# Row blocks 8 to 15 of a normalised input transposed by DMA in place of TensorE

## The edit

The transposes on TensorE and the copies on ScalarE are left out for row blocks 8 to 15 (those of blocks 2 and 3). In their place SP issues one transposing DMA for each, straight from `xsb` into `hT`; SP waits until the row block is normalised, and until the last projection that read this `hT` buffer has ended. The v projections of blocks 2 and 3 wait for these DMAs. VectorE, which used to wait for TensorE's transposes of two row blocks earlier before it wrote an `xsb` buffer again, waits for the DMA of two row blocks earlier (row blocks 10 to 15). SP issues the DMAs of row blocks 8 to 11 ahead of the stores of row blocks 4 to 7, and those of 12 to 15 ahead of the stores of 8 to 11.

```diff
-        HALVES = [(gs, h) for gs in range(4) for h in range(2)] + [16] + list(range(4, 16))
+        HALVES = [(gs, h) for gs in range(4) for h in range(2)] + [16] + list(range(4, 8))
...
+        m_flip = [sem(f"m_flip{i}") for i in range(2)]
...
+        def flipped(gs):
+
+            return m_flip[(gs + 1) % 2], 16 * ((gs - 8) // 2 + 1)
...
                     for gs in ([16] if b == S else range(4 * b, 4 * b + 4)):
+                        if 8 <= gs < 16:
+                            pe.wait_ge(*flipped(gs))
+                            continue
                         pe.wait_ge(a_ev.sem, a_ev.n(gs))
...
                     for kind in ("c", "za", "b"):
                         project(b, kind, j)
-                    if b < 3:
-                        transposes(4 * b + 4 + j, (j + 1) % 2)
...
                     take_za(b, j)
-                    if b < 3:
-                        evacuate(4 * b + 4 + j)
...
-                dve.wait_ge(pe_tr.sem, pe_tr.n((2, 1) if gs == 16 else (3, 1) if gs == 4 else 16 if gs == 5 else gs - 2))
+                if gs in range(10, 16):
+                    dve.wait_ge(*flipped(gs - 2))
+                else:
+                    dve.wait_ge(pe_tr.sem, pe_tr.n((2, 1) if gs == 16 else (3, 1) if gs == 4 else 16 if gs == 5 else gs - 2))
...
+            def flip(gs):
+
+                b = gs // 4
+                c0 = (gs % 4) * 128
+                sp.wait_ge(d_xs.sem, d_xs.n(gs))
+                sp.wait_ge(pe_ch.sem, pe_ch.n((b - 2, "b", 3)))
+                t.dma_start_transpose(out=hT[b % 2][:, :, c0:c0 + 128],
+                                      in_=xsb[(gs + 1) % 2][:, :]).then_inc(m_flip[(gs + 1) % 2], 16)
...
-            for gs in OUTS[5:13]:
+            for gs in range(8, 12):
+                flip(gs)
+            for gs in OUTS[5:9]:
                 store_y(gs)
-                if gs + NXS < 16:
-                    load_x(gs + NXS)
+                load_x(gs + NXS)
+            for gs in range(12, 16):
+                flip(gs)
+            for gs in OUTS[9:13]:
+                store_y(gs)
```

More of the change, by code:

```diff
@@ L252, in build_program @@
         a_g = Count(sem("a_g"), [2, 3])
-        a_ev = Count(sem("a_ev"), SUBS)
+        a_ev = Count(sem("a_ev"), SUBS[:9])
         a_ch = Count(sem("a_ch"), [c for c in CHUNKS if c[1] in ("v", "zb", "u", "za")])
@@ L259, in build_program @@
         d_g = Count(sem("d_g"), [0, 1])
-        d_xs = Count(sem("d_xs"), HALVES)
+        d_xs = Count(sem("d_xs"), HALVES + list(range(8, 16)))
         d_ev = Count(sem("d_ev"), range(4))
```

## What the kernel has to compute

```python
def layer(x):                                        # per prompt: x is 2048 x 1024, f32
    h = x * rsqrt(mean(x * x) + EPS) * norm_g
    b, c, u, z_a, v, z_b = split(h @ w_in)           # 1024 -> 6 x 512
    y_a = b * conv3(c * u) * silu(z_a)               # causal, 3 taps
    y_b = ((window_mean(v) - v) @ pool_w) * pool_scale * silu(z_b)   # windows 2, 4, 8, 16
    return x + concat(y_a, y_b) @ w_out
y = layer(x); y = y * rsqrt(mean(y * y) + EPS) * final_g
# the same for 16 samples x 4 positions per core, with carried states (row block 16 below)
```

## The kernel as it stood

| | |
|---|---|
| time, median of three runs | 279.77 us (278.48 to 279.98) |
| the profiled execution: its own time, and span of its slowest core | 278.9 us, 277.2 us |
| spans of the eight cores | 274.2 to 277.2 us |
| mean granted clock of TensorE, share of full | 0.986 to 0.995 |
| PE busy | 259.7 us (94%) |
| DVE (VectorE) busy | 166.9 us (60%) |
| ACT (ScalarE) busy | 104.8 us (38%) |
| POOL (GpSimd) busy | 97.9 us (35%) |
| DMA moved | 27.28 MB, mean 98 GB/s |

### Its profile

One profiled execution on the slowest core, in us unless ns is written; L12 is line 12 of the kernel. 1 busy time (PEld: TensorE's weight loads), 2 busy tenths in 40 slices (PEclk: granted clock), 3 DMA queues, 4 the chain that ended last, 5 costly groups with the idle time before them and its releaser, 6 DMA issues.

```text
span 277.2 us, 4533 instructions; the slowest of 8 cores (274.2 to 277.2 us)
## 1 busy us (share of the span) xinstructions
PE 259.7 (94%) x1411; PEld 121.4 (44%) x1411; DVE 166.9 (60%) x270; ACT 104.8 (38%) x189; POOL 97.9 (35%) x139
## 2 busy tenths in 40 slices
PE   6989999999699999999899999999999999998980
PEld 2244555555255444444444444444444444443430
DVE  2653487667669634778837635788566317655473
ACT  2625333244344664143423762333334332222131
POOL 1658886011314298700002598400012981000121
PEclk9999999999799999999999999999999999999998
DMA  6999999999207490000004930000003400000033
GB/s 140 268 176 169 162 166 176 207 208 207 90 0 248 150 310 20 0 2 1 2 0 168 299 141 0 1 4 0 0 0 154 156 0 2 0 1 1 2 151 153
DMA packets 9833, 27.28 MB, mean 98 GB/s; under 512 B 2897, under 2 KB 4049, under 8 KB 9041
## 3 DMA queue, kind: packets, MB, share of 16 engines
q1 hardware_dynamic: 7554, 18.47, 20.4%
q0 software_dynamic: 2256, 8.52, 18.7%
HBM read 26.26 MB, written 9.24 MB: 128 GB/s over the span
## 4 chain that ended last, share of the span: by engine, by line
PE 43%; POOL 16%; DVE 13%; DMA 13%; issue 9%; ACT 3%; POOLq 1%; DVEq 1%; ACTq 0%
PE pP L376 15%; DMA w_out_bf<-w_out 13%; PE pO L423 11%; PE pP L423 10%; POOL s2buf L848 6%; POOL s4buf L848 4%; PE pP L321 2%; POOL s8buf L848 2%; DVE sa L706 2%; DVE A L699 2%; ACT A L567 2%; PE pP L328 2%; DVE cu_ext L688 2%; DVE xsb L633 2%; DVE mix L678 2%
## 5 line engine op out<-in xcount | busy, mean ns | idle before, releaser
L376 PE MATMUL pP<-hT,w_in_bf 128*128 128x512 bf16 x768 | 172.8, 379 | 1.2 <-DVE hT L649 0.7
L376 PEld LDWEIGHTS pP<-hT,w_in_bf 128*128 128x128 bf16 x768 | 73.5, 98 | 86.0 <-issue 1.9
L815 POOL TENSOR_SCALAR rh<-ssh 128x1 f32<-128x1 f32 (+1 forms) x17 | 4.8, 284 | 123.7 <-ACT junk L496 123.7
L496 ACT ACTIVATE junk<-hsb 128x1024 bf16<-128x1024 f32 (+1 forms) x17 | 18.0, 1057 | 46.0 <-DVE hsb L722 46.0
L423 PE MATMUL pO<-w_out_bf,mix 128*128 128x512 bf16 x128 | 30.4, 391 | 2.7 <-DMA w_out_bf<-w_out 2.7
L567 ACT ACTIVATE A<-cu_ext,consts_sb 128x512 f32<-128x512 f32 x16 | 11.5, 722 | 54.5 <-DVE cu_ext L688 52.1
L423 PE MATMUL pP<-w_out_bf,mix 128*128 128x512 bf16 x128 | 28.9, 379 | 2.4 <-DVE sa L706 2.4
L732 DVE SCALAR_TENSOR_TENSOR hsb<-hsb,rh,fgb 128x1024 f32<-128x1024 f32 (+1 forms) x17 | 22.4, 1316 | 5.4 <-POOL rh L818 4.0
L848 POOL TENSOR_TENSOR s2buf<-v_ext 128x526 f32<-128x526 f32 (+3 forms) x16 | 23.0, 1435 | 1.7
L496 ACT ACTIVATE junk<-xt 128x1024 bf16<-128x1024 f32 x16 | 16.9, 1055 | 13.5 <-DMA xt<-xp 13.3
L699 DVE SCALAR_TENSOR_TENSOR A<-cu_ext,consts_sb,A 128x512 f32<-128x512 f32 x16 | 12.4, 773 | 15.2 <-ACT A L567 15.2
(11 more groups left out here) (88 smaller groups left out, 245.8 us busy)
## 6 DMA issues: line engine op xcount, KB each, us to landing
xt<-xp SPq DMA_DIRECT2D x16, 512.0 KB, 5.8
yp<-hsb SPq DMA_DIRECT2D x16, 512.0 KB, 2.9
w_in_bf<-w_in POOLq DMA_DIRECT2D x4, 1024.0 KB, 23.2
w_out_bf<-w_out POOLq DMA_DIRECT2D x2, 1024.0 KB, 31.2
w_in_bf<-w_in POOLq DMA_DIRECT2D x4, 256.0 KB, 7.2
w_in_bf<-w_in POOLq DMA_DIRECT2D x2, 512.0 KB, 10.4
v_ext_s<-sp SPq DMA_DIRECT2D x1, 480.0 KB, 11.7
nps<-v_ext_s SPq DMA_DIRECT2D x1, 480.0 KB, 5.9
```

Source lines behind the costliest of these rows:

```text
L376: ins = t.matmul(bank[:, 0:n], lhsT=w_in[:, off + kc * width:off + kc * width + 128], rhs=hT_of(b)[:, kc, 0:n], start=(kc == 0), stop=(kc ...
L496: t.activation(out=junk[0:m, :], in_=src[0:m, :], func=AF.Square, accum_out=dst[0:m, gs:gs + 1]).then_inc(a_sq.up((kind, gs)), 1)
L815: t.tensor_scalar(out=dst[0:m, gs:gs + 1], in0=src[0:m, gs:gs + 1], scalar1=1.0 / D, scalar2=EPS, op0=ALU.mult, op1=ALU.add).then_inc(p_ow ...
```

## On the chip

The kernel needs nearly the same time, 0.46% more.

The changed kernel takes 280.50 us against 279.02 us (medians), ratio 1.0046 with a 95% interval of 1.0028 to 1.0064. The profiled execution took 279.82 us; its cores' spans are 273.6 to 278.3 us.

The account below looks back on a forecast made before the run. The prediction took TensorE to bound the kernel through the projections: 279.8 us less 2.7 us of transposes, with nothing for ScalarE's copies or the DMA transfers, gives 277.1, stated as 277.0 us, range 275.5 to 284.

Parts of the forecast that it names:

- TensorE bounds the kernel where the change acts: Through the blocks of projections TensorE was said to go from matmul to matmul almost without a gap, so it sets the time.
- The 0.86 us wait for VectorE: Ahead of the output projection, waiting for the gate product; removing the fourth group of transposes was said only to lengthen it.
- The sum, 2 x 3 x 0.45 = 2.7 us: Blocks 1 and 2 each lose three groups of transposes between projections, 0.45 us each: 2.7 us off the path.
- slow transfers: The strongest way to a slower kernel: transposing DMAs slow and one after another; slower had a chance of 0.25.
- The transfers were in time: The eight added 256 KB DMA transfers were said to cost nothing while in time, at two to three times a store.
- the tightest use: Scratch buffer: normalising row block 11 overwrites what row block 9's transfer reads, leaving that transfer 12.0 us.
- ScalarE's copies, counted at nothing: Eight ScalarE copies out of PSUM go away; ScalarE is not the limit, so nothing was counted for them.
- The contrary case: Three 20 us transfers from 115.58 us end 23 us late in each of two blocks: about 323 us; slower 0.25.

## Review

### Why the prediction was wrong

**The main cause.** At the end of the loop over j (u, c, za and b of each quarter) TensorE waits for VectorE's last gate product (b times silu of za) before the output projection. In block 1 VectorE's chain set that end, 0.3 us later than TensorE would have, and in block 2 the two were level (with VectorE's chain cut and the transposes kept, block 1 got 0.3 us shorter and block 2 not at all), so time taken from TensorE alone could not bring it forward. VectorE's chain begins late, when GpSimd's window sums let it go, and takes the normalising of two row blocks of the next block along. The change took the transposes of eight row blocks out of TensorE's stream, and TensorE's waits for VectorE grew instead: ahead of the output projection from 0.86 to 2.21 us in block 1 and from 0.57 to 1.90 in block 2, with the output projection of block 1 starting 45.69 us after the block's first projection in both kernels. The proof is the changed kernel with those two normalisings moved behind the loop, into VectorE's idle time: 276.35 us, ratio 0.9909 (0.9878 to 0.9939), where the change alone has 1.0046. VectorE's chain cut by about the same time with the transposes kept gave 0.9988 (0.9962 to 1.0014): neither half alone made the kernel measurably faster.

**The step that failed: "TensorE bounds the kernel where the change acts".** It was read from matmuls that follow each other almost without a gap. The 0.86 us wait for VectorE at the end of the stretch was seen and was taken for a wait that concerns only the last of four groups of transposes. But what matters is what the awaited gate product had waited for. In block 1 it started 0.48 us after TensorE's last projection had ended, so TensorE was not what held it, and time taken out of the stream anywhere since TensorE's last wait comes to the same wait. The chain of waits of the kernel before, cut to 114.6 to 138.8 us, has no piece of TensorE in it up to the output projection.

**The sum, 2 x 3 x 0.45 = 2.7 us** (two blocks, three groups of transposes, 0.45 us each). The size was right for the stream, not for the path. Block 1's wait grew by 2.21 - 0.86 = 1.35 us, which is three groups, those at j = 1 to 3; the group at j = 0 went into another wait for VectorE that the kernel before does not have. After the change, core 3, TensorE's waits (in total, times, longest us):

```profile
PE pP L431 <- DVE sa L713: 5.1, 3, 2.2
...
PE pW L394 <- DVE mix L685: 1.0, 2, 0.5
```

With the two normalisings moved the medians differ by 2.7 us, but that this equals the sum is chance: the group at j = 0 still goes into that other wait (0.46 us in block 1), and the trace shows 1.22 us off block 1 and 0.92 off block 2, not 1.35 each.

**What made it slower than no change.** The prediction had only slow transfers as a way to a slower kernel, and the clock in no term. Behind the 2.2 us wait the granted clock fell from full to half (2.4 to 1.2 GHz) in four of eight cores, for about eight of the output projection's first 16 matmuls, which took 5.30 us in place of 3.61; block 1's output projection to block 2's took 60.92 us there and 59.24 in a core without the fall, so it costs 1.7 us, and the slowest core counts. With six matmuls whose result nothing uses put into the wait, it was 0.92 us, the clock held behind it in all eight cores of the trace, and the kernel took 279.15 us, ratio 1.0005 (0.9974 to 1.0035). In the kernel with neither TensorE nor a DMA transposing row blocks 8 to 15 the wait was 1.86 us, the clock held there, and the ratio was 0.9974 (0.9943 to 1.0005). The two agree that the fall is the loss; the intervals alone are too wide to price it, the 1.7 us come from the traces.

**What held.** The transfers were in time. They had been taken at two to three times a 2.9 us store and land in 3.1 us, median, 5.8 at most in the slowest core (6.8 in any); the tightest use left 12.0 us. ScalarE's copies, counted at nothing, brought nothing: it is busy 7.5 us less. The Trainium skill, Advanced Engine Details and Errata, X-Bar Transpose (TRN2), says that transposing DMAs are as fast as regular ones on this chip; the trace agrees, with 3.1 us for 256 KB transposed against 3.0 us for the plain 256 KB store of the samples. The contrary case, transfers of 20 us and a time of 323 us, did not come near; no run shows a transfer of that length.

### What to carry to other kernels

Before time is taken from the busiest engine, cut the chain of waits to the stretch and see whether that engine is in it. Where a gapless stream ends in a wait, look at what it waits for. Where that operation started well after the stream had given it its input (here 0.48 us), the stream is not the limit, and what is taken from it only lengthens the wait; where that operation had waited for the stream itself (0.18 us, with VectorE's chain shortened), the stream is the limit in spite of the wait. Two engines within half a microsecond of each other must both be relieved; here the second half was free, two VectorE operations moved about 12 and 17 us later, into its idle time. And a wait of TensorE that grows can cost more than itself, so look at the granted clock behind it.

### What the runs showed of the hardware

A wait of 2.20 to 2.22 us after a long full stream was followed by the half clock in four cores and by the full clock in the four others of the same execution; waits of up to 1.93 us ahead of the output projections of blocks 1 and 2 were followed by the full clock in every core of every kernel that was profiled. Where the clock fell the 16 matmuls took 5.30 us in place of 3.61, about half of them slow. The eight transposing DMAs added 8,447 packets, nearly all under 512 bytes (11,345 against 2,897), and still landed as fast as a plain store, in 3.1 us for 256 KB against 2.9 for 512 KB. SP spent 1.22 us on issuing most of them, where most plain stores took 0.34 to 0.36.
